# A decoder trunk with a mixture of experts: rows gathered as float32 and cast on the way, one transfer per expert, query weights cast straight into SBUF, six experts precast

**Profiler page.** The page is one execution under the profiler, slowest core; times in us unless marked ns, Lnnn a source line. Parts: engine busy times, 40 slices in busy tenths (PEclk is TensorE's granted clock), DMA queues, the critical chain, the costliest instruction groups (busy, mean ns, idle before and its releaser), DMA issues.

```text
span 2781.4 us, 40653 instructions; the slowest of 8 cores (2729.6 to 2781.4 us)
## 1 busy us (share of the span) xinstructions
PE 1803.1 (65%) x15825; PEld 1229.1 (44%) x15825; DVE 1094.8 (39%) x1580; ACT 913.6 (33%) x1288; POOL 439.3 (16%) x541
## 2 busy tenths in 40 slices
PE   1999996888653366656626897779944656466510
PEld 1777673344343355545512333335543545354410
DVE  0666552655441122222235563545451122122259
ACT  1588776445211122222212334532211222122200
POOL 1000000000031233332200000000022232333200
PEclk8999997999776688888967997569967788788865
DMA  8399999996599999999964758779579999999967
GB/s 118 52 137 138 139 137 148 152 158 176 119 193 196 208 219 209 214 210 212 245 241 171 214 151 130 126 131 201 180 145 189 225 202 210 205 208 201 211 244 269
DMA packets 103564, 503.20 MB, mean 181 GB/s; under 512 B 44025, under 2 KB 44153, under 8 KB 52450
## 3 DMA queue, kind: packets, MB, share of 16 engines
q0 software_dynamic: 79984, 311.42, 65.4%
q1 hardware_dynamic: 23394, 189.18, 20.1%
HBM read 906.09 MB, written 209.43 MB: 401 GB/s over the span
## 4 chain that ended last, share of the span: by engine, by line
PE 43%; DMA 29%; another core or an unknown queue 8%; DVE 7%; issue 6%; ACT 6%; POOL 1%; DVEq 0%; ACTq 0%; SPq 0%; POOLq 0%
DMA wex<-w 20%; PE ps L625 10%; PE ps L683 7%; PE ps L724 6%; PE ps L545 4%; PE ps L547 4%; DMA wsl<-win 3%; PE ps L694 3%; DMA xg<-hrow,g_itok 2%; DMA xs<-xe 2%; PE ps L594 2%; PE ps L526 2%; ACT z L892 1%; PE ps L585 1%
## 5 line engine op out<-in xcount | busy, mean ns | idle before, releaser
L683 PE MATMUL ps<-xT,wex 128*128 128x128 bf16 x6208 | 426.7, 238 | 402.9 <-DMA wex<-w 363.9
L683 PEld LDWEIGHTS ps<-xT,wex 128*128 128x128 bf16 x6208 | 416.2, 108 | 438.8 <-issue 426.4
L1351 DVE TENSOR_TENSOR hid<-ps,sa 128x256 bf16<-128x256 f32 x97 | 41.2, 425 | 836.4 <-ACT sa L958 799.1
L958 ACT ACTIVATE sa<-ps 128x256 f32<-128x256 f32 x97 | 37.2, 383 | 814.1 <-PE ps L683 716.3
L694 PE MATMUL ps<-wex,hid 128*128 128x512 bf16 x776 | 193.6, 394 | 95.3 <-DVE hid L1351 80.8
L855 ACT ACTIVATE z<-ps,cf_sb 32x300 bf16<-32x300 f32 x256 | 236.0, 922 | 32.9 <-PE ps L526 30.4
L1593 POOL DMA_INDIRECT ysc<-y,g_idst x97 | 99.0, 1021 | 793.8 <-DVE y L1359 763.7
L1098 DVE SCALAR_TENSOR_TENSOR Y<-ps,cf_sb,fs 32x300 bf16<-32x300 f32 x256 | 134.8, 527 | 132.1 <-ACT fs L869 128.9
L1359 DVE TENSOR_SCALAR y<-ps,g_gate 128x512 f32<-128x512 f32 x194 | 144.2, 749 | 73.8 <-PE ps L694 64.4
L625 PE MATMUL ps<-wout,z 128*128 128x512 bf16 (+1 forms) x640 | 163.4, 414 | 0.0
L965 ACT ACTIVATE y<-ps,g_gate 128x512 f32<-128x512 f32 x194 | 131.3, 687 | 63.1 <-PE ps L694 59.4
(11 more groups left out here) (213 smaller groups left out, 2535.4 us busy)
## 6 DMA issues: line engine op xcount, KB each, us to landing
wex<-w POOLq DMA_DIRECT2D x141, 1024.0 KB
wbf<-w POOLq DMA_DIRECT2D x51, 1024.0 KB, 22.2
wex<-wbf SPq DMA_DIRECT2D x17, 3072.0 KB, 21.4
hres<-rt SPq DMA_DIRECT2D x17, 1024.0 KB, 14.0
wsl<-win POOLq DMA_DIRECT2D x16, 1024.0 KB, 19.0
rt<-xe SPq DMA_DIRECT2D x9, 1024.0 KB, 21.4
cq_h<-hres SPq DMA_DIRECT2D x9, 1024.0 KB, 9.0
cq_ya<-ysc SPq DMA_DIRECT2D x9, 1024.0 KB, 7.2
```

Of the source, the lines that this page charges most:

```text
L683: m = pe.matmul(PH_[:, c:c + 128], lhsT=w13[:, kc, c:c + 128], rhs=xt[:, kc, :], start=(kc == 0), stop=(kc == NJ - 1))
```

**Starting point.**

| | before |
|---|---|
| median of 3 runs | 2768.5 us (2765.62 to 2821.06) |
| the profiled execution's own time | 2782.53 us |
| its span, core 0 (cores: 2729.6 to 2781.4) | 2781.4 us |
| TensorE busy | 1803.1 us (65%) |
| VectorE, ScalarE, GpSimd busy | 1094.8, 913.6, 439.3 us |
| software DMA queue | 79984 packets, 311.42 MB, 65.4% of 16 engines |
| hardware DMA queue | 23394 packets, 189.18 MB, 20.1% of 16 engines |
| convolution and projection of layer 0 | to about 796 us |
| expert stage of layer 0 | about 796 to 1414 us |
| keys, values, queries; attention; projection | to about 2077 us |
| expert stage of layer 1 | about 2077 to 2663 us |

**Reference program.**

```python
# layer 0: Conformer convolution mixer; layer 1: sliding-window GQA with sinks
h = layer_norm(ALPHA * h + mix, ln_mix_g[layer], ln_mix_b[layer])
ffn = hier_moe(h, ...)        # 32 experts, 2 per token, D = 2048, F = 256
h = layer_norm(ALPHA * h + ffn, ln_ffn_g[layer], ln_ffn_b[layer])

# hier_moe
hid = silu(xt @ w1[e]) * (xt @ w3[e]) * gate      # for the two experts of a token
out = sum over its experts of hid @ w2[e]
```

**Patch.**

- Of layer 0, 6 experts (was 9) are cast to memory ahead.
- `w13` and `w2` become one input `wexp`, and an expert is loaded by one transfer of 3 MB in place of three of 1 MB; an overflow tile's weights by one indirect transfer with one index per partition in place of three.
- `hrow` and ScalarE's copy into `hbt` go. The row gathers read the float32 rows of `hres` and cast them on the way.
- `wbq` goes. The key, value and query weights are cast straight into SBUF by the GpSimd queue, among the last tiles of layer 0's expert stage.
- In the convolution one precast transfer is outstanding in place of two; in the projection each waits for its row tile.

```diff
-CVT = ([5 + (27 * i + 13) // 9 for i in range(9)], [5 + (27 * i + 13) // 8 for i in range(8)])
+CVT = ([5 + (27 * i + 13) // 6 for i in range(6)], [5 + (27 * i + 13) // 8 for i in range(8)])
 NY = 4
-CONV_CASTS = 18
...
-    w13_d = din("w13", [2, NEXP * 256, 4096])
-    w2_d = din("w2", [2, NEXP * 128, 4096])
-    w13_f = w13_d.rearrange("l r m -> (l r) m")
-    w2_f = w2_d.rearrange("l r m -> (l r) m")
+    wex_d = din("wexp", [2 * NEXP * 128, 12288])
...
-    hrow = [dtmp(f"hrow{i}", [ROWS[i], D], BF16) for i in range(2)]
     ysc = [dtmp(f"ysc{i}", [2 * ROWS[i], D]) for i in range(2)]
     wbf = [dtmp(f"wbf{i}", [len(CVT[i]) * 128, 12288], BF16) for i in range(2)]
-    wbq = dtmp("wbq", [128, NJ * 2560], BF16)
...
-    def third(l, e, c):
-        if c < 2:
-            return w13_d[l, e * 256:(e + 1) * 256, :].rearrange("(p a) m -> p a m", a=2)[:, c, :]
-        return w2_d[l, e * 128:(e + 1) * 128, :]
+    def expert(l, e):
+        return wex_d[(l * NEXP + e) * 128:(l * NEXP + e + 1) * 128, :]
...
-            h, n = (d_ws[s], 16) if SOURCE[l][i] == 'kept' else (d_wp[s], 48)
+            h, n = (d_ws[s], 16) if SOURCE[l][i] == 'kept' else (d_wp[s], 16)
...
-    THIRDS = [[('e', l, k, c) for k in range(len(CVT[l])) for c in range(3)] for l in range(2)]
-    casts = THIRDS[0][:CONV_CASTS]
-    for i in range(10):
-        casts += THIRDS[0][CONV_CASTS + i:CONV_CASTS + i + 1] + [('q', i)]
-    casts += THIRDS[1]
-    cast_no = {k: n for n, k in enumerate(casts)}
+    cast_no = {k: n for n, k in enumerate((l, k, c) for l in range(2) for k in range(len(CVT[l])) for c in range(3))}
...
             for i, (c0, n) in enumerate(tiles):
-                x = row_no[l, i]
                 if l == 0 and i + 1 < len(tiles):
                     norm_out(i + 1, (0,))
                 if i > 0:
                     turn_out(i - 1)
-                    logits_out(i - 1)
                 if l == 0 and i + 1 < len(tiles):
                     norm_out(i + 1, (1,))
+                if i > 0:
+                    logits_out(i - 1)
                 row_std((l, i), n)
-                act.wait_ge(v_ln.sem, v_ln.at[l, i])
-                if x > 1:
-                    act.wait_ge(*r_hw.of(x - 2))
-                act.copy(hbt[l][x % 2][0:n, :], rt[l][x % 3][0:n, :]).then_inc(a_hb.sem, 1)
...
-            for h in range(2):
-                dve.tensor_scalar(out=r["widx"][:, h, :], in0=wrow[:], scalar1=2.0, scalar2=float(h), op0=ALU.mult, op1=ALU.add)
-            dve.tensor_copy(out=r["widx"][:, 2, :], in_=wrow[:]).then_inc(v_rt.sem, 1)
+            dve.tensor_copy(out=r["widx"][:], in_=wrow[:]).then_inc(v_rt.sem, 1)
...
-        def keep(l, k, c):
-            n = cast_no['e', l, k, c]
-            if n > 1:
-                pool.wait_ge(*r_cv.of(n - 2))
-            pool.dma_start(out=wbf[l][k * 128:(k + 1) * 128, c * 4096:(c + 1) * 4096], in_=third(l, CVT[l][k], c)).then_inc(r_cv.sem(n), 16)
-
-        def keep_q(i):
-            n = cast_no['q', i]
-            pool.wait_ge(*r_cv.of(n - 2))
-            src = wkv_d[:, i * 4096:(i + 1) * 4096] if i < 2 else wq_d[:, (i - 2) * 4096:(i - 1) * 4096]
-            pool.dma_start(out=wbq[:, i * 4096:(i + 1) * 4096], in_=src).then_inc(r_cv.sem(n), 16)
+        def keep(l, k, c, deep=2):
+            n = cast_no[l, k, c]
+            if n >= deep:
+                pool.wait_ge(*r_cv.of(n - deep))
+            pool.dma_start(out=wbf[l][k * 128:(k + 1) * 128, c * 4096:(c + 1) * 4096], in_=expert(l, CVT[l][k])[:, c * 4096:(c + 1) * 4096]).then_inc(r_cv.sem(n), 16)
...
-            for c in range(3):
-                dst = WEX[l][s][:, c * 4096:(c + 1) * 4096]
-                if SOURCE[l][i] == 'cast':
-                    pool.dma_start(out=dst, in_=third(l, e, c)).then_inc(d_wp[s], 16)
-                else:
-                    src, nr = (w13_f, 2 * NEXP * 256) if c < 2 else (w2_f, 2 * NEXP * 128)
-                    pool.indirect_dma_start(out=dst, out_offset=None, in_=src, in_offset=bass.IndirectOffsetOnAxis(ap=R[l]["widx"][:, c, e:e + 1], axis=0),
-                                            bounds_check=limits[nr - 1], oob_is_err=False).then_inc(d_wp[s], 16)
+            if SOURCE[l][i] == 'cast':
+                pool.dma_start(out=WEX[l][s][:, :], in_=expert(l, e)).then_inc(d_wp[s], 16)
+            else:
+                pool.indirect_dma_start(out=WEX[l][s][:, :], out_offset=None, in_=wex_d[:, :], in_offset=bass.IndirectOffsetOnAxis(ap=R[l]["widx"][:, e:e + 1], axis=0),
+                                        bounds_check=limits[2 * NEXP * 128 - 1], oob_is_err=False).then_inc(d_wp[s], 16)
+
+
+        def load_qkv(i):
+            last = NE[0] - NSLOT
+            if i == last:
+                pool.dma_start(out=wkv[:].rearrange("p k m -> p (k m)"), in_=wkv_d[:, :]).then_inc(d_wkv, 16)
+            for q in {last + 1: (2,), last + 2: (3,), last + 4: (0, 1)}.get(i, ()):
+                pool.dma_start(out=wqr[q][:].rearrange("p k m -> p (k m)"), in_=wq_d[:, 8192 * q:8192 * (q + 1)]).then_inc(r_wq.sem(q), 16)
...
-                pool.indirect_dma_start(out=XG[l][g % NXG][:], out_offset=None, in_=hrow[l][:, :],
+                pool.indirect_dma_start(out=XG[l][g % NXG][:], out_offset=None, in_=hres[2 * l][:, :],
...
-            for i in range(2):
-                pool.wait_ge(*r_hw.of(row_no[l, NT[l] - 1 - i]))
+            for i in range(3):
+                pool.wait_ge(*r_hr.of(hr_no[l, NT[l] - 1 - i]))
...
+                if l == 0 and i >= NE[0] - NSLOT:
+                    pool.wait_ge(p_y.sem, p_y.at[0, i, 3])
+                    load_qkv(i)
...
-            if j >= 2:
-                keep(0, *todo.pop(0))
-                if j % 3 == 2 and j > 2:
-                    keep(0, *todo.pop(0))
+            if j >= 2 and j % 3 and todo:
+                keep(0, *todo.pop(0), deep=1)
...
+            pool.wait_ge(p_proj.sem, p_proj.at[0, i, 0])
             if todo:
                 keep(0, *todo.pop(0))
-            keep_q(i)
...
-                sp.wait_ge(a_hb.sem, a_hb.at[l, i])
-                sp.dma_start(out=hrow[l][a:a + n, :], in_=hbt[l][x % 2][0:n, :]).then_inc(r_hw.sem(x), 16)
...
-        def load_wq(q):
-            sp.wait_ge(*r_cv.of(cast_no['q', 2 * q + 2]))
-            sp.wait_ge(*r_cv.of(cast_no['q', 2 * q + 3]))
-            sp.dma_start(out=wqr[q][:].rearrange("p k m -> p (k m)"), in_=wbq[:, 8192 * (q + 1):8192 * (q + 2)]).then_inc(r_wq.sem(q), 16)
-
         last = NE[0] - NSLOT
-        sp.wait_ge(*r_cv.of(cast_no['q', 0]))
-        sp.wait_ge(*r_cv.of(cast_no['q', 1]))
-        sp.wait_ge(p_y.sem, p_y.at[0, last, 3])
-        sp.dma_start(out=wkv[:].rearrange("p k m -> p (k m)"), in_=wbq[:, 0:8192]).then_inc(d_wkv, 16)
-        sp.wait_ge(p_y.sem, p_y.at[0, last + 1, 3])
-        load_wq(2)
-        sp.wait_ge(p_y.sem, p_y.at[0, last + 2, 3])
-        load_wq(3)
         for i in (7, 8, 9):
             sp.wait_ge(*r_hr.of(hr_no[0, i]))
+        sp.wait_ge(p_y.sem, p_y.at[0, last + 2, 3])
         load_h(0)
         sp.wait_ge(p_y.sem, p_y.at[0, last + 3, 3])
         load_h(1)
         sp.wait_ge(p_y.sem, p_y.at[0, last + 4, 3])
-        load_wq(0)
-        load_wq(1)
```

More of the change, by code:

```diff
@@ L233, in build @@
     wpr = [sb("wout", [128, NJ, D], P0 + 38400, BF16), sb("wo", [128, NJ, D], P0 + 38400, BF16)]
-    gam, bet, rt, hbt, hTf, wrt, lgall, lgt = [], [], [], [], [], [], [], []
+    gam, bet, rt, hTf, wrt, lgall, lgt = [], [], [], [], [], [], []
     for l in range(2):
@@ L239, in build @@
         ro = ((P0, P0 + 8192, XB + 31232), (XS2 + 36864, XS2 + 20480, XS2 + 28672))[l]
-        ho, fo = ((XB + 39424, XB), (XS2 + 45056, XS2 + 53248))[l]
+        fo = (XB, XS2 + 53248)[l]
         gam.append(sb(f"gam_mix{l}", [128, D], go))
@@ L243, in build @@
         rt.append([sb(f"rt{l}_{i}", [128, D], a) for i, a in enumerate(ro)])
-        hbt.append([sb(f"hbt{l}_{i}", [128, D], ho + i * 4096, BF16) for i in range(2)])
         hTf.append(sb(f"hTf{l}", [128, NJ, 128], fo))
@@ L259, in build @@
         for name, shape, dt in (
-                ("gate", [128, nti], F32), ("itok", [128, nti], U32), ("idst", [128, nti], U32), ("widx", [128, 3, nov], U32),
+                ("gate", [128, nti], F32), ("itok", [128, nti], U32), ("idst", [128, nti], U32), ("widx", [128, nov], U32),
                 ("fd", [128, nti], F32), ("ft", [128, nti], F32), ("END", None, None), ("gk", [128, 2, nt], F32), ("gmax", [128, nt], F32), ("gd", [128, nt, 4], F32), ("gexp", [128, nt, 4], F32),
@@ L375, in build @@
     r_hr = Ring(nc, "d_hr", 3)
-    r_hw = Ring(nc, "d_hw", 2)
     d_wp = [sem(f"d_wp{s}") for s in range(NSLOT)]
@@ L432, in build @@
     ln_no = {k: i for i, k in enumerate(ROWS_LN)}
-    a_hb = Tick(nc, "a_hb", LI)
     p_turn = Tick(nc, "p_turn", LIQ)
@@ L1290, in route @@
                               in1=cfv('iota')[:, 0:nti].unsqueeze(1).broadcast_to([128, n2, nti]), op=ALU.is_equal).then_inc(vc.sem, 1)
-            for i in range(2):
```

(21 more changed lines are left out.)

**Forecast.** The prediction took the DMA engines to bound the two expert stages. It added 105 us, removed 35 and perhaps 10, and came to net +60 us: 2828 us, range 2745 to 2880.

**Effect.** Change in run time: +2.0%.

| | before | after |
|---|---|---|
| median | 2774.24 us (2765.62 to 2821.06, 4 runs) | 2825.36 us (2824.24 to 2827.54, 4 runs) |
| ratio | | 1.0196, 95% interval 1.016 to 1.0231 |
| profiled execution: slowest core, mean of the cores | 2781.4, 2752.6 us | 2823.2, 2812.3 us |

The kernel became slower by about 2%, some 54 us; whether by more or by less than 2%, the interval leaves open. Some executions of every kernel fall into a slower group, and the ratios, the 54 us and all comparisons here use the faster group alone. Measured beside the experiments, the kernel before took 2802.5 and 2796.6 us, 22 to 28 us more than here; stages are therefore compared between kernels measured together where they can be.

The account below looks back on a forecast made before the run.

Parts of the forecast that it names:

- Three experts at 31 us: Layer 0's expert stage: three more experts cast there, 20 us each against 9.5 us kept as bfloat16, add 31 us.
- Float32 rows at 29 and 25 us: Expert stages: gathering float32 rows reads 9.6 MB more in layer 0 and 8.4 MB in layer 1, adding 29 and 25 us.
- Half of 40 us at the junction: End of layer 0: 6.3 MB of key, value and query weights queue with the last result scatters, 40 us, 20 reaching the end.
- 35 us back from fewer descriptors and longer rows: Overflow tiles and expert weights: 66 fewer indirect issues of 128 descriptors and longer weight rows together save an estimated 35 us.
- the rival that the forecast feared most: Short packets cost more than allowed and longer rows run faster, paying back 105 us, ending at 2768 us; no separate chance.
- 10 us back in the projection: Projections: removing ScalarE's copies, which stood before TensorE's wait for z (29.8 us), saves perhaps 10 us.
- Nineteen casts fewer before the expert stage, given nothing: Convolution stage: nineteen casts leave it, TensorE busy 593 of 730 us though DMA is at 0.92; credited with no gain.

**Why the prediction was right on the total and wrong in half of its steps.**

The forecast was 2828 us, the kernel took 2825.36. The forecast summed +105 us of new DMA work, -35 for fewer and longer transfers, -10 for the projection. The mean of the cores rose by 60 us as forecast, but as +108 (50 and 19 in the two expert stages, 39 at the junction, the gap between the last expert matmul of layer 0 and the first key matmul) less 54 (45 in the projection, 9 in the convolution) and some 6 us of small terms. For the expert stages the forecast came to +50 net (31, 29 and 25, less the 35), and they took 69; for the junction it had 20, and it took 39. For all that stands before the expert stages it had 10 us back, and 54 came. That these errors cancel to within a few microseconds is luck.

**The main cause of the slowdown is more casting of float32 in stages that the DMA engines bound.** In the expert stages their packets fill 567 of 584 and 553 of 583 us before, and 606 of 634 and 556 of 602 us after, and TensorE's wait for expert weights rose from 174 to 232 and from 205 to 219 us (mean of the cores). What is cast there was before cast, or copied as bfloat16, in stages with room. With only three experts fewer precast, the kernel took 1.0155 times its time and the expert stage of layer 0 630 us, against 585 in a kernel measured beside it that kept nine. With only the query, key and value weights cast at the end of layer 0, the kernel took 1.0114 times its time, and the junction grew from 43 to 86 us. With only the rows gathered as float32, it took 1.0169 times its time. In layer 1 the rows are the cause, since with bfloat16 rows put back into the changed kernel its expert stage took 581 us, as before; but there the engines' packets had grown by 3 us only and their idle time by 16, so how the rows lengthen the stage is not shown.

**Three experts at 31 us: mechanism right, the size too small.** The forecast priced an expert at 20 us when cast in the expert stage and 9.5 us when kept as bfloat16. By their packets (128 rows of 24576 B, 2253 to 2399 ns each when cast, 1153 to 1215 ns each when kept) the prices are 18 to 19 and 9.2 to 9.7 us. All packets of the stage took 34 us more with three experts fewer kept. The stage grew by 45, for 11 us more of idle engines, which no term of the sum had.

**Float32 rows at 29 and 25 us: close in the changed kernel, too small alone.** A bfloat16 row took a DMA engine 184 to 188 ns, a float32 row cast on the way 371 to 385 ns, so about 2100 and 1880 rows cost 26 and 22 us. With the bfloat16 rows put back into the changed kernel, the stages fell by 24 and 21 us. That this is the rows' own price is partly chance: their packets fell by 26 and 22 us, those of weights and results rose by 17 and 15 (a cast weight row of 24576 B took 2391 and 2341 ns beside bfloat16 rows, 2290 and 2253 beside float32 ones), and the idle time fell by 17 and 15. Alone, on the kernel before, the same part cost 46 to 51 us in layer 0 and about 41 in layer 1, of which the rows' packets are 29 and 23; what makes it dearer there stays open.

**Half of 40 us at the junction: the size missed by half.** The forecast let 20 us of 40 us of queued casts reach the end; 39 to 42 did. On the slowest core the last scatter grew by the forecast 20 us, from 14 to 34, but the next loads grew too, from 8.6 to 22. The forecast counted the queue's order only, and not that the next stage's first loads run beside the casts. With all query weights moved behind the scatter, the scatter fell to 8.6 us, the loads grew to 40, and the gap fell only to 70 us. The Trainium skill, "DMA: Bandwidth & Descriptors", section "Two DMAs through the same engine are not ordered", says that descriptors of one queue on one engine start in order, and its section "Queues, rings and completion order" that an engine goes round between the queues it has work for. The first fits the scatter here, the second the loads.

**35 us back from fewer descriptors and longer rows: wrong.** This was the step with no row behind it. A skipped row took about 10 ns of one engine: a third fewer of them is 3 to 4 us a stage. Three rows of 8 KB took 2333 ns in layer 1, one of 24 KB 2324. So the rival that the forecast feared most, that short packets and short rows cost so much that the whole 105 us come back, is out as well. With one transfer per expert alone the kernel was slower, 1.0048 times its time: it gained up to 9 us in the expert stage of layer 1, and lost 7 to 9 before the first expert and 8 at the junction. Before the first expert VectorE waited 13.8 us for the last store of bfloat16 rows, which took 45 us to land, where it took 21 in the kernel before; at the junction the last scatter took 17 us in place of 14 and the loads behind it 9.6 in place of 8.6, which is about half of the 8. The Trainium skill, again "DMA: Bandwidth & Descriptors", section "Measured (HBM→SBUF, 128 partitions, SWDGE, issued from GpSimd)", gives 341 GB/s for a transfer of 1 MB and 425 for one of 16 MB. These experiments show nothing of that gain from 1 MB to 3: the transfers stood in line behind each other at either size. That section of the Trainium skill has about 10.5 ns for a packet of its smallest transfer, and the 10 ns of a skipped row here are close to it.

**10 us back in the projection: 45.** The idea was right, that ScalarE's copy of each normalised row tile stands, in order, between it and the z that TensorE waits for. But the copy's price was not its 1.9 us. ScalarE first waited for VectorE to finish the tile (31.2 us in ten waits), and TensorE waited 39.5 us in nine waits for z. Without copies it waited 9.7 us in one:

```profile
PE ps L607 <- ACT z L876: 9.7, 1, 9.7
```

Most of the rest goes with the clock: TensorE was busy 171 of 200 us in the middle of that stage and 191 after, and the granted clock, whose levels are 1.2 and 2.4 GHz, was 0.92 and 0.98 of the full; of the stage's 640 main matmuls 87 took over 520 ns before and 20 after, and together they took 163.4 us and then 149.2 (all on the slowest core). 30 us of waits and 14 of these matmuls are about the 45. The rival cause, the casts' load on the DMA engines, is out as the first limit: with the copies in place the projection took 304 to 305 us whether the DMA share in its middle was 0.98 (before), 0.53 (the bfloat16 rows put back into the changed kernel) or 0.49 (the query, key and value weights alone cast late). It seems to be the second: with the copies gone and all casts left the stage took 278 us, with waits of 26 us for two other tiles, and in the changed kernel, with nine casts in place of nineteen and 14 us of such waits, 260. No kernel took the casts away alone once the copies were gone.

**Nineteen casts fewer before the expert stage, given nothing: at least 9 us.** The forecast had them all leave the convolution stage; nine left the convolution and ten the projection behind it. All kernels with nine casts in the convolution, one at a time, took 431 us there, all with eighteen, two at a time, 440 to 448. The loads of the input weights, before and after (how many, their size, and the median us from issue to landing):

```profile
wsl<-win POOLq DMA_DIRECT2D x16, 1024.0 KB, 19.0
```

```profile
wsl<-win POOLq DMA_DIRECT2D x16, 1024.0 KB, 8.7
```

No kernel changed this alone, so it is shown only by this split. The ten that left the projection are part of its 45 us, as said above.

**The parts alone add up to more than the whole.** Their ratios, 1.0169, 1.0114, 1.0155 and 1.0048, sum to some 135 us, and the change cost 54. The runs account for about half of the difference: the projection gave 19 us more once both copies and casts were gone, the convolution 9, and the large transfers' delay of the row store (7 to 9 us before the first expert matmul of layer 0, 7 in layer 1) can't occur where there is no such store. Much of the rest seems to lie in the expert stages: beside float32 rows the cast weights of 3 MB transfers took 11 to 21 us a stage less packet time than beside bfloat16 rows. Rows alone, with transfers of 1 MB, show nothing of the kind; why was not found.

**What to carry to other kernels.**

Where a stage is bound by DMA engines, cost a cast by what the engines spend on it (here 18 to 19 us for an expert read as float32, 9.2 to 9.7 us for one read as bfloat16) and pay for it in a stage that has room; the prepared bfloat16 copies of the weights were worth their extra memory traffic (three experts fewer cost 45 us of the expert stage). Judge a small copy on an in-order engine by the wait that it puts ahead of the next instruction, not by its own duration. And count no saving from fewer descriptors or larger transfers unless a row shows what the small ones cost, above all where transfers already queue up back to back.

**What the runs showed of the hardware that was not expected.**

A skipped row of an indirect transfer takes about 10 ns of a DMA engine, so nearly empty tiles cost little: some 18000 skipped rows took 11 us of the expert stage of layer 0. A gathered row of 8 KB cast to 4 KB takes twice the time of one of 4 KB copied, 371 to 397 ns against 183 to 188: the time follows the bytes read, as it does for the weights (2253 to 2399 ns for a row of 24576 B cast, 1153 to 1215 ns for one copied). And one store of half a megabyte, the last before the expert stage, took 45 us to land beside loads of 3 MB and 21 us beside loads of 1 MB; earlier stores of the same size in the kernel before took 3 to 46 us, by what ran beside them.
